# Diagonal matrices of the expert weights: built by VectorE, four rows per operation, instead of by ScalarE one row at a time

**Profile.** One profiled execution on the slowest core, in us unless ns is written; L12 is line 12 of the kernel. 1 busy time (PEld: TensorE's weight loads), 2 busy tenths in 40 slices (PEclk: granted clock), 3 DMA queues, 4 the chain that ended last, 5 costly groups with the idle time before them and its releaser, 6 DMA issues.

```text
span 2638.5 us, 21001 instructions
## 1 busy us (share of the span) xinstructions
PE 2021.0 (77%) x7424; PEld 1032.1 (39%) x7424; DVE 1101.2 (42%) x2615; ACT 422.1 (16%) x1105; POOL 1107.6 (42%) x1059
## 2 busy tenths in 40 slices
PE   4635899777999877999877777789999975656564
PEld 2432445223445323535322222238868842222221
DVE  3367755865263975254885444421011230000001
ACT  1201331111131111131111111111022210000000
POOL 0005766777575777675777777730000000000000
PEclk9667999999999999999999999999999977777887
DMA  6117999999999999999999999965644269999996
GB/s 216 64 63 271 406 365 392 372 370 408 397 395 359 394 368 405 400 404 351 392 367 400 385 409 409 409 259 142 158 100 125 98 287 423 426 426 428 426 427 262
DMA packets 229885, 867.91 MB, mean 329 GB/s; under 512 B 24192, under 2 KB 26880, under 8 KB 217488
## 3 DMA queue, kind: packets, MB, share of 16 engines
q0 software_dynamic: 147456, 536.94, 52.4%
q1 hardware_dynamic: 82320, 329.57, 32.9%
HBM read 865.37 MB, written 1.05 MB: 328 GB/s over the span
## 4 chain that ended last, share of the span: by engine, by line
PE 43%; DMA 29%; DVE 10%; POOL 10%; issue 5%; ACT 2%; SPq 1%; DVEq 0%; ACTq 0%
DMA rows<-in_peer_v,idx 14%; PE psum L1635 14%; PE psum L1534 13%; PE psum L1526 6%; POOL rows L591 5%; DMA rows<-in_w_e_gate 5%; DMA rows<-in_w_e_down 5%; POOL rows L600 4%; DMA rows<-in_w_e_up 3%; PE psum L1825 3%; DMA rows<-in_gla_w_in 2%; DVE rows L869 2%; PE psum L1515 2%; PE psum L1842 1%; PE psum L1782 1%
## 5 line engine op out<-in xcount | busy, mean ns | idle before, releaser
L1635 PE MATMUL psum<-rows,diag 128*128 128x512 f32 x2048 | 1003.0, 625 | 235.3 <-DMA rows<-in_peer_v,idx 186.7
L869 DVE CUSTOM_DVE_ANT_0 rows<-rows,px 128x1024 f32<-128x1024 f32 x512 | 617.2, 1224 | 318.0 <-DMA rows<-in_peer_u,idx 308.2
L591 POOL DMA_INDIRECT rows<-in_peer_u,idx x512 | 555.1, 1084 | 432.3 <-DVEq L625 210.2
L1635 PEld LDWEIGHTS psum<-rows,diag 128*128 128x128 f32 x2048 | 370.8, 195 | 819.4 <-DMA rows<-in_peer_v,idx 422.2
L600 POOL DMA_INDIRECT rows<-in_peer_v,idx x512 | 548.6, 1072 | 208.3 <-PE psum L1635 105.2
L1534 PE MATMUL psum<-work,rows 128*128 128x256 f32 (+1 forms) x1664 | 285.7, 334 | 0.7 <-ACT work L1178 0.7
L1534 PEld LDWEIGHTS psum<-work,rows 128*128 128x128 f32 x1664 | 259.3, 193 | 30.2 <-issue 5.5
L1289 ACT ACTIVATE diag<-ident,wgt 128x128 f32<-128x128 f32 x512 | 169.3, 389 | 354.9 <-DVE wgt L877 352.4
L1825 PE MATMUL psum<-rows,work 128*32 128x512 f32 x896 | 137.7, 696 | 101.3 <-DMA kept<-in_w_e_up 47.3
L1526 PE MATMUL psum<-rows,work 128*128 128x512 f32 (+1 forms) x452 | 202.6, 603 | 7.3 <-ACT work L1178 4.4
L1178 ACT ACTIVATE work<-psum 128x512 f32<-128x512 f32 (+4 forms) x171 | 87.6, 523 | 631.6 <-PE psum L1526 201.0
(11 more groups left out here) (273 smaller groups left out, 1300.8 us busy)
## 6 DMA issues: line engine op xcount, KB each, us to landing
rows<-in_w_e_gate SPq DMA_DIRECT2D x28, 2048.0 KB, 20.0
rows<-in_w_e_up SPq DMA_DIRECT2D x28, 2048.0 KB, 21.6
rows<-in_w_e_down SPq DMA_DIRECT2D x28, 2048.0 KB, 20.2
rows<-in_w_in SPq DMA_DIRECT2D x32, 1024.0 KB, 9.5
rows<-in_gla_w_in SPq DMA_DIRECT2D x24, 1024.0 KB, 18.6
rows<-in_peer_w_query SPq DMA_DIRECT2D x16, 1024.0 KB, 9.2
rows<-in_mla_w_o SPq DMA_DIRECT2D x8, 1024.0 KB, 9.8
rows<-in_peer_u,idx POOLq DMA_INDIRECT x512, 7.9
```

Of the source, the lines that this page charges most:

```text
L591: pool.indirect_dma_start(out=u_rows[:, n % RU, :], out_offset=None, in_=a["peer_u"][g // 2], in_offset=bass.IndirectOffsetOnAxis(ap=idx[: ...
L869: V_.tensor_tensor_reduce(out=u, in0=u, in1=px[:, g % 2, :], scale=1.0, scalar=0.0, op0=ALU.mult, op1=ALU.add, accum_out=hid[:, r:r + 1]). ...
L1635: last = mm(psum[:, 6 + c, :], diag[:, n % DIAGS, :], v_rows[:, n % RV, c * BANK:(c + 1) * BANK], start=r == 0, stop=r == P - 1)
```

**Old kernel.**

- time, median of 3 runs: 2654.48 us (2651.73 to 2657.46)
- the profiled execution's own time: 2640.24 us
- its span in the profile: 2638.5 us
- TensorE matmul busy: 2021.0 us (77%)
- VectorE busy: 1101.2 us (42%)
- ScalarE busy: 422.1 us (16%)
- GpSimd busy: 1107.6 us (42%)
- row stream, first to last `diag`: 245.4 to 1745.9 us

**Computes.**

```python
def peer_ffn(x, w_query, sub_keys, u_tab, v_tab):          # x: 256 tokens x 1024, blocks of 128 tokens
    def one_block(xi):
        ...                                                # top-k: idx, best (128 tokens x 8 heads x 16)
        gate = jax.nn.softmax(best, axis=-1)
        u = u_tab[idx]
        h = jax.nn.gelu(jnp.einsum('bthkd,btd->bthk', u, xi).astype(jnp.float32), approximate=False)
        w = (gate * h).astype(xi.dtype)
        return jnp.einsum('bthk,bthkd->btd', w, v_tab[idx])
    ...
```

**Change tried.** VectorE makes `diag` for four rows in one `tensor_tensor` of 128 x 512 (the identity, repeated four times, times the four weights, each repeated along 128 columns), at every fourth row of its own stream. The ring of diagonals holds 8 in place of 10, that is two batches. The wait for free slots in it (`v_used`) stands in VectorE's stream now, and ScalarE's stream of rows has gelu alone.

```diff
-DIAGS, LEAD = 10, 2
+DIAGS, LEAD, BATCH = 8, 2, 4
 BLK, LAG = 8, 12
...
 (VectorE, in row(n), behind n -= LAG - LEAD - BLK)
                     dve.wait_ge(gelu_ready, n // BLK)
                     V_.tensor_tensor(wgt[:, c], gel[:, c], gate[:, g % 2, c], ALU.mult).then_inc(wgt_ready, 1)
+                n -= BLK
+                if n >= 0 and n % BATCH == 0 and n < NU:
+                    dve.wait_ge(wgt_ready, n // BLK + 1)
+                    if n >= DIAGS:
+                        dve.wait_ge(v_used, n - DIAGS + BATCH)
+                    full = [P, BATCH, P]
+                    V_.tensor_tensor(diag[:, n % DIAGS:n % DIAGS + BATCH, :], ident[:].unsqueeze(1).to_broadcast(full),
+                                     wgt[:, n % P:n % P + BATCH].unsqueeze(2).to_broadcast(full), ALU.mult).then_inc(diag_ready, 1)
...
 (ScalarE, in row(n))
                     A_.activation(gel[:, c], hid[:, c], ACT.Gelu).then_inc(gelu_ready, 1)
-                n -= LAG - LEAD
-                if 0 <= n < NU:
-                    if n % BLK == 0:
-                        act.wait_ge(wgt_ready, n // BLK + 1)
-                    if n >= DIAGS:
-                        act.wait_ge(v_used, n - DIAGS + 1)
-                    A_.activation(diag[:, n % DIAGS, :], ident[:], ACT.Copy, scale=wgt[:, n % P:n % P + 1]).then_inc(diag_ready, 1)
...
 (TensorE, in row(n))
-                pe.wait_ge(diag_ready, n + 1)
+                pe.wait_ge(diag_ready, n // BATCH + 1)
```

**Outcome.** About level: a run takes 0.46% more time than it did.

| | before | changed |
|---|---|---|
| time, median of 37 runs each | 2652.74 us (2644.02 to 2676.66) | 2665.95 us (2649.01 to 2685.74) |
| ratio to before, 95% interval | | 1.0046 [1.0032, 1.006], so +12 us (8 to 16) |
| span of the profiled execution | 2638.5 us | 2662.1 us |
| VectorE busy | 1101.2 us | 1183.2 us |
| ScalarE busy | 422.1 us | 267.8 us |

The kernel is slower by 0.46%. Single executions of either kernel scatter over 33 to 37 us, so one span says little about a loss of 12 us; the two profiles differ by 23.6 us. The traces are asked only where the time goes.

What follows compares the result with a forecast made beforehand. The prediction took the row stream to be bound by gathers on the DMA engines, and by VectorE beside routing. With 8 us of added VectorE work, 2654.5 + 8 = 2662 us, 8 times in 10 between 2645 and 2684 us.

Steps and rivals of the forecast that it cites:

- slower as the likeliest outcome: Whole kernel: slower by over 0.2% was given a chance of 0.50, within 0.2% 0.28, faster by over 0.2% 0.22.
- the main term: VectorE's stream: 128 added operations, 88 us; 15 us beside three routings if nothing is hidden, half counted, 8 us.
- The price of the operation: VectorE's new 128 x 512 operation: about 0.69 us each by a straight line, 88 us in all, 0.17 us a row.
- Beside routing: Three routings with some 30 rows each, VectorE tightest at 74.88 of 80 us: 15 us unhidden, half counted, 8 us.
- filled to the last microsecond: Stretch from 860 to 940 us, some 28 rows: seven added operations, 4.9 us, fill VectorE completely.
- The step that failed: Row stream: most added VectorE work falls into its 308.2 us of waiting for U rows and costs nothing.
- the picture of what bounds the stream: Row stream: gathers bind, DMA share 1.02 to 1.03, 391 to 409 GB/s; GpSimd close behind, 61 to 63 of 80 us.
- The relief of ScalarE: ScalarE's row stream: 512 operations, 169.3 us, leave an engine that mostly waits; a few us gained at most.
- The strongest rival of the forecast: Attention and routing stages: ScalarE empties PSUM banks earlier, TensorE stalls less, about 2642 us; faster by over 0.2%: 0.22.
- The weights' lateness "which the change keeps": TensorE's wait for diagonals, 44.4 us, 17 times: mostly late weights, which the change leaves as they are.
- The wait for V rows "seldom binds": VectorE's wait for TensorE's use of V rows: seldom binds, as slots belong to rows at least 15 behind, V follows by 12.

**Why the prediction was right, and where it was not.**

The forecast was 2662 us against 2654.5 before, +8 us, and slower as the likeliest outcome. Measured were 2665.95 us, +12 us (8 to 16) over the kernel before. The direction and the main term were right. Its size is partly luck, and one step failed.

**The main cause.** VectorE's 88 us of added work, at the places where the change puts it, carry the loss. The kernel of before with the same 128 operations of 128 x 512 added on VectorE, their result unused and the diagonals still from ScalarE, ran at 1.0044 [1.0021, 1.0066] of before; the change itself at 1.0046 [1.0032, 1.006]. With a reduction of like length and only one SBUF input in their place it was 1.0043 [1.002, 1.0067]. The load is not enough to tell the cost at other places, as the last paragraph of this section shows.

**The price of the operation** was right: 0.69 us from a straight line between a short and a long VectorE operation, 690 ns measured; 88 us in all, 88.4 measured. (For a stretch of 80 us with seven of them the forecast wrote 4.9 us where 7 x 0.69 is 4.8, which changes nothing.)

**Beside routing** the forecast took VectorE to be the tight engine, counted 3 x 30 rows at 0.17 us a row, 15 us, and then half of it, 8 us. With the added operations beside routing alone the kernel lost 9 us (4 to 14). That VectorE has little time to spare there was right. The size agrees only because two errors cancel: the stretches with routing work on VectorE hold 149 rows, not 90, and so 38 operations or 26 us; and of that about a third reached the end, not half. In one execution of each kernel these rows took 376.0 us before, 334.9 of them with VectorE busy, and 385.5 us in the changed kernel, with 359.1 busy: even there VectorE was not filled to the last microsecond, as the forecast had it.

**The step that failed** is that work added elsewhere falls where VectorE waits for U rows and costs nothing. The waiting was there (308.2 us before, 287.9 us with the operations outside routing added alone), but these 90 operations cost 7 us (2 to 12), about 0.08 us each. Idle time in the sum over an engine was read as idle time that nothing else depends on. With it goes the picture of what bounds the stream: the forecast named the DMA engines, with GpSimd's issuing close behind, "not counting gaps". Counted with its gaps GpSimd is full. From the dot product of row 372 to that of row 511, 363.78 us in the kernel before, it was busy with gathers for 278.45 us, and the rest are 280 gaps of 0.30 us; it never waited longer. So whatever makes a gather longer makes the stream longer, and a gather begun beside a dot product is held until that ends (last section). With the 90 operations added outside routing the same rows took 370.58 us, with GpSimd busy for 285.19 us, the same gaps between, and VectorE idle for almost half of the time. The traces show where a loss of this kind lies, in longer gathers. They don't settle what lengthened them: that moved dot products held them is argued, since no run here removes the holds, and single executions of one kernel differ by as much (in the changed kernel's own trace these rows took 363.80 us, no more than before, and the loss lies in other rows).

**The relief of ScalarE** was put at a few us at most, since it mostly waited. Taking 154 us off its busy time bought nothing that can be seen: with the load added at the same places and ScalarE's work kept the loss was the same. The strongest rival of the forecast, PSUM banks emptied earlier and 2642 us, did not come.

**The weights' lateness "which the change keeps".** TensorE's wait for diagonals was not kept, it rose from 44.4 to 69.2 us, since the second four rows stand later in VectorE's stream. Holding ScalarE's diagonals back to that same place, with no work added to VectorE, gave 0.999 [0.9965, 1.0015], so the place by itself costs nothing; but TensorE's wait stayed at 46.7 us there, and so the price of the longer wait was not measured. The loss does not follow it: at 55.1 us of this wait the kernel with the unused operations added lost 12 us, and at 55.4 us the one with both batches made right behind the weights lost 2 us (-5 to 8).

**The wait for V rows "seldom binds".** It bound 11 times, for 35.7 us. A ring of 12 diagonals in place of 8 took it away, and the ratio was 1.0031 [1.0003, 1.0059] in place of 1.0046; the intervals overlap, so what the wait costs is not settled, only that it is not the main part.

**What stays open.** Both batches made right behind the weights, with the ring of 12, ran at 1.0006 [0.9982, 1.0029], a small loss or none; the same pairs as mere extra work, the diagonals from ScalarE, at 1.0118 [1.0086, 1.015]. VectorE's added time by itself explains neither. For the rows 372 to 511 the first took 368.94 us with GpSimd busy for 285.10, the second 390.20 us with 306.64, at the same VectorE work (199.28 and 200.70 us): the gathers of the second were longer, and GpSimd again never waited more than its 0.30 us. What made them longer was not tested; ScalarE's relief is among what differs, and so is the ring of 12. In the first the traces show VectorE's idle time before the diagonals down from 37.7 to 4.0 us and TensorE's wait for them down from 69.2 to 55.4 us, but which of these, if any, gives the 10 us back was not isolated.

**What to carry to other kernels.**

An engine at 42% on average can be nearly full in the stages that matter (89% beside routing here): price added work by the stretch, and a little of it even where the engine idles, when it sits in a ring with tight gathers. Count an engine's fixed gaps before you call it the one behind the bottleneck. Moving work off an engine that mostly waits gained nothing here, and the engine it went to had no time to spare at the places that matter. When single executions scatter by more than the effect, put the suspected work in alone and compare many executions; one trace's difference in span (23.6 us here, against 12) is not the effect.

**What the hardware showed that was not expected.**

**VectorE holds GpSimd's gathers.** A gather takes GpSimd 0.94 us to issue. If it starts while VectorE is in a dot product (both inputs in SBUF), it ends 0.81 us after the dot product. (One begun in the last 0.13 us of a dot product ends no earlier than that by its own 0.94 us, so it shows nothing.) The timeline of GpSimd and then of VectorE in the kernel with the one-input reduction added (columns: start, duration, engine, operation):

```profile
1606.01 0.94 POOL L593 DMA_INDIRECT rows<-in_peer_u,idx  x1 [0.30 <-issue]
1607.25 1.46 POOL L602 DMA_INDIRECT rows<-in_peer_v,idx  x1 [0.31 <-issue]
1609.02 0.94 POOL L593 DMA_INDIRECT rows<-in_peer_u,idx  x1 [0.30 <-issue]
1610.26 1.01 POOL L602 DMA_INDIRECT rows<-in_peer_v,idx  x1 [0.31 <-PE psum L1643]
1611.58 0.94 POOL L593 DMA_INDIRECT rows<-in_peer_u,idx  x1 [0.30 <-issue]
1612.82 1.51 POOL L602 DMA_INDIRECT rows<-in_peer_v,idx  x1 [0.30 <-PE psum L1643]
```

```profile
1606.67 1.23 DVE L871 CUSTOM_DVE_ANT_0 rows<-rows,px 128x1024 f32<-128x1024 f32 x1 [1.77 <-DMA rows<-in_peer_u,idx]
...
1609.23 1.23 DVE L871 CUSTOM_DVE_ANT_0 rows<-rows,px 128x1024 f32<-128x1024 f32 x1 [1.33 <-DMA rows<-in_peer_u,idx]
...
1610.58 0.76 DVE L884 TENSOR_REDUCE spare<-ident 128x9 f32<-128x576 f32 x1
1612.30 1.23 DVE L871 CUSTOM_DVE_ANT_0 rows<-rows,px 128x1024 f32<-128x1024 f32 x1 [0.96 <-DMA rows<-in_peer_u,idx]
```

The V gather begun at 1607.25 us ends at 1608.71, 0.81 after the dot product's end at 1607.90; that begun at 1612.82 ends at 1614.33, 0.80 after 1613.53. Over the trace of before, 246 gathers began more than 0.2 us ahead of the end of a dot product, and 240 of them ended 0.77 to 0.85 us after it; in the changed kernel also 28 of the 31 begun inside the new operation. Beside a reduction or a max, with one input, none was held: all 16 and all 89 of them took at most 1.0 us. The Trainium skill, page "SBUF — State Buffer", section "Who interferes with whom", says that a VectorE instruction with two SBUF inputs contends with a GpSimd instruction that reads SBUF, and that the port pair they share is an exclusive lock. The trace agrees, for a gather too, whose row numbers `idx` lie in SBUF.

**The stream has more than one rhythm.** Two gathers a row and the gap of 0.30 us behind each keep GpSimd full. The rows 372 to 511 in four kernels (columns as for the stretches above: VectorE's busy time is the third, GpSimd's the fifth), in turn before, the operations outside routing added, both batches right behind the weights, and the pairs as mere extra work:

```profile
1376.58:1740.36 363.78, 278.71 (x564) 97.39 (x564) 178.24 (x314) 46.30 (x155) 278.45 (x281) 0.99 1.02 402
1384.73:1755.31 370.58, 276.59 (x564) 96.61 (x564) 200.89 (x349) 46.34 (x156) 285.19 (x281) 1.00 1.01 395
1391.07:1760.01 368.94, 272.58 (x556) 95.25 (x556) 199.28 (x348) 4.74 (x19) 285.10 (x276) 1.00 1.01 391
1396.55:1786.75 390.20, 276.47 (x556) 97.13 (x556) 200.70 (x348) 46.33 (x155) 306.64 (x275) 0.98 0.98 369
```

In each the stretch is GpSimd's busy time and 0.30 us per gather, and nothing else. In the good rhythm each V gather starts near the end of the hold and takes 1.0 us, so a row takes 0.94 + 0.30 + 1.01 + 0.30 = 2.55 us and the DMA engines move 409 GB/s. Where the dot product comes late against the V gather, as in the two fences above, the gather takes 1.5 us. From 1560 to 1640 us the kernel with extra operations beside routing only, none of them in this stretch, issued 59 gathers at 62.21 / 59 = 1.05 us and 383 GB/s, before 63 at 0.97 us and 409 GB/s, with identical instructions. This fits the scatter of single executions, 33 us in the kernel before, but what puts the stream in one rhythm or the other was only seen, not tested.
